# Second half of a two-block layer on one core: the first query of each tile from raw residual transposes by halves, root and shift part put on the scores, seven rows' sums ahead of head one's query

## The chip, the cores and the metric

One core of one Trainium2 chip runs the whole program. The metric is device time in microseconds (us) of one launch. Three runs of the kernel before gave 1253.6, 1255.67 and 1258.91.

## What is computed

The reference is a hybrid layer (convolution, attention and state space branches, then a gated feed-forward) followed by a second block; 256 tokens of width 1024, float32. The change lies at the join of the second block's attention and its expert stage (PEER). Cut to what matters, with its own names:

```python
x = x + g1 * mixed                                   # last attention residual
h2 = rmsnorm(x, norm2_g) * (1.0 + sc2) + sh2
q = h2 @ peer_wq                                     # 8 heads, 2 x 128 a head
s = einsum('chpk,pnk->chpn', q, sub_keys)            # 2 lists of 128 scores a head
sv, si = top_k(s, 16)
cand = sv[:, :, 0, :, None] + sv[:, :, 1, None, :]   # 256 candidates
top_v, top_pos = top_k(cand, 16)
gate = softmax(top_v)
act = gelu(einsum('cd,chkd->chk', h2, expert_u[eid]))
y = einsum('chk,chkd->cd', gate * act, expert_v[eid])
x = x + g2 * y
return rmsnorm(x, final_g)
```

## The kernel before, in words

Tokens are two tiles of 128. All engines' programs are written out by hand and joined by semaphores; each engine issues strictly in the order of its program, so where an instruction waits, all behind it on that engine wait. TensorE (PE) multiplies, VectorE (DVE), ScalarE (ACT) and GpSimd (POOL) do the rest; SP and POOL issue DMAs. Float32 products take four passes; up to the second block's `v2` they are split into three products of rounded halves (`mm3`), whose high part ACT makes (L1169) and whose low part DVE (L1651) and POOL (L1481) make in `split_lo`.

The weights come as units of 1 MB: `wo2` (output projection, units 1 and 3 the pooling half, 0 and 2 the attention half; `wo2_part`, L968) and `wq` (one a head). `hT_part(2)` and `tile_transposes(2, ...)` (L778) start the second block; the modulation vectors `modT` (norm scale 80:88, shift 72:80) are ready before that, from sums over 1-column matmuls (L460). `broadcast_half` (L567) spreads a diagonal over all partitions by a matmul, ACT copies the half out (`half_copy`, L1179).

Tile 0 of the last attention residual is done first. PE: `wo2` products for tile 0 (`wo2_first`), then two of tile 1's four, then `transposes_of(0)` (L992) of the normalised x, `first_query(0)` (L1013) chunk by chunk as ACT delivers `hT` (`hT_tile`, L1156, scale and shift put on), `first_scores(0)` (L1019), the rest of tile 1's products, broadcasts 3 (scale row) and 4 (shift row), `query_tile(1, 0)` (L1002, head one for tile 0), and then tile 1's transposes, first query and scores. DVE: gate product (L1985), addition to x (L1988), mean (L1993), reciprocal (L1997), normalising (L1999). ACT: square (L1357), root (L1359), `hT_tile`, and copies of the query (L1364) and of the scores (L1367).

DVE then routes: `route_first_eight` (L2054 to L2085) gives eight indices for tile 0, `route_keys` and `route_pairs` the rest (L2019 to L2115), `less_maximum` (L2127) ends a half head. `scale` and `shift` (L2157) turn the normalised tile into h2 for the dot products.

The expert stage is 256 steps n (head, tile, rank). POOL issues one indirect DMA a step (L1531): 128 rows of 8 KB, u and v of the chosen expert for each token, into one of up to 17 buffers. `ROW_JOINS` says from which step a buffer joins (10 to 17 are weights' places that a head's query has to leave first), `ROW_BEFORE` which step's buffer is taken otherwise: the step waits until PE has summed that one (`row_used`). DVE's `dot_product(n)` (L2148) multiplies u with h2; ACT's `weigh(n)` is gelu, gate and a diagonal (L1393, L1396, L1400); PE's `expert_sums` (L1070) is two matmuls of 512 columns with that diagonal, four records of the trace. Between them stand the queries of heads 1 to 7 (`head_query`, L480) after `ROWS_BEFORE_QUERY[h]` sums and their scores (`sub_scores`, L1049) four or six sums later.

## Time and profile before

| | |
|---|---|
| runs | 1253.6, 1255.67, 1258.91 us |
| the profiled execution | 1258.82 us, its span 1257.1 us |
| PE busy | 1117.8 us, 89% |
| DVE, ACT, POOL busy | 68%, 38%, 37% |
| granted PE clock, mean | 0.964 of 2.4 GHz |
| moved by DMA | 413.08 MB, mean 329 GB/s |

Times in the views are counted from the span's start. In a row of a timeline the first number is the start, the second the duration; x is the number of instructions merged into it; what stands in brackets is how long the engine was idle before it and who released it. A merged row can last longer than to the next row's start, since the modelled tail of a matmul overlaps the next one.

### The profile page before, as it was taken

Reading aid. Unit: us, or ns where it says so; the run is one execution under the profiler, and the core shown is the slowest. Engines: PE = TensorE matmul, PEld = TensorE weight load, DVE = VectorE, ACT = ScalarE, POOL = GpSimd, SP = SyncE. Lnnn points to the kernel's source line nnn. Section 1 sums busy time; section 2 is a strip of 40 time slices with the busy share of each in tenths; the row PEclk is TensorE's granted clock in tenths of the full one; section 3 lists DMA queues with packets and bytes.
Section 4 is the critical chain, followed back from the end, with each engine's and each line's share of the span. In section 5 each row is a group of like instructions: output and inputs, shape, how many; then the busy total and the mean of one; then the engine's idle time right before and its main releaser. Section 6 shows DMA issues by size and latency. Waiting matters only on the chain.

```text
span 1257.1 us, 14837 instructions
## 1 busy us (share of the span) xinstructions
PE 1117.8 (89%) x4750; PEld 732.8 (58%) x4750; DVE 856.9 (68%) x1919; ACT 480.1 (38%) x1110; POOL 470.9 (37%) x355
## 2 busy tenths in 40 slices
...
GB/s 380 258 213 238 272 268 190 212 234 168 288 276 277 329 292 142 170 291 75 411 422 419 421 421 420 422 421 421 422 422 421 421 421 422 420 421 422 421 422 158
DMA packets 57230, 413.08 MB, mean 329 GB/s; under 512 B 6480, under 2 KB 6480, under 8 KB 7120
## 3 DMA queue, kind: packets, MB, share of 16 engines
...
HBM read 411.26 MB, written 1.05 MB: 328 GB/s over the span
## 4 chain that ended last, share of the span: by engine, by line
PE 57%; DMA 28%; DVE 8%; ACT 4%; issue 2%; SPq 0%; POOL 0%; ACTq 0%; DVEq 0%
PE ps L1070 15%; DMA ring<-in_experts,idx 9%; DMA areaB<-in_experts,idx 8%; PE ps L493 6%; PE ps L495 6%; PE ps L494 6%; PE ps L534 5%; PE ps L480 3%; DMA small<-in_experts,idx 3%; DMA spare<-in_experts,idx 3%; DMA hT<-in_experts,idx 3%; PE ps L752 2%; PE ps L598 2%; PE ps L968 2%; DMA areaB<-in_mod_w 2%
## 5 line engine op out<-in xcount | busy, mean ns | idle before, releaser
L1393 ACT ACTIVATE act<-now 128x1 f32<-128x1 f32 x256 | 50.9, 199 | 266.9 <-DVE now L2148 265.0
L1070 PE MATMUL ps<-areaB,mod_sum 128*128 128x512 f32 x248 | 122.4, 623 | 24.0 <-ACT mod_sum L1400 23.9
L1640 DVE SCALAR_TENSOR_TENSOR mod_sum<-mod_ring,cols,mod_sum 128x256 f32<-128x256 f32 x294 | 123.4, 496 | 0.0
L1481 POOL TENSOR_TENSOR w_lo<-ring,w_hi 128x512 fp32r<-128x512 f32 x41 | 100.0, 2455 | 59.4 <-ACT w_hi L1169 59.3
L1531 POOL DMA_INDIRECT areaB<-in_experts,idx x62 | 70.4, 1135 | 129.6 <-DVE idx L2085 61.5
L1070 PE MATMUL ps<-ring,mod_sum 128*128 128x512 f32 x204 | 100.7, 628 | 16.0 <-ACT mod_sum L1400 16.0
L1400 ACT ACTIVATE mod_sum<-small,act 128x128 f32<-128x128 f32 x256 | 102.8, 401 | 23.5 <-ACT act L1396 0.4
L1651 DVE TENSOR_TENSOR w_lo<-ring,w_hi 128x1536 fp32r<-128x1536 f32 x41 | 85.5, 2107 | 30.5 <-ACT w_hi L1169 30.5
L2148 DVE CUSTOM_DVE_ANT_0 areaB<-areaB,xn 128x1024 f32<-128x1024 f32 x62 | 75.5, 1224 | 43.0 <-DMA areaB<-in_experts,idx 42.7
L1070 PEld LDWEIGHTS ps<-areaB,mod_sum 128*128 128x128 f32 x248 | 45.4, 194 | 95.2 <-ACT mod_sum L1400 52.6
L493 PE MATMUL ps<-hT_h,w_lo 128*128 128x256 f32 x352 | 99.4, 282 | 0.8 <-DVE hid_l L1881 0.8
L495 PE MATMUL ps<-hT_h,w_hi 128*128 128x256 f32 x352 | 99.6, 283 | 0.0
L1169 ACT ACTIVATE w_hi<-ring 128x2048 fp32r<-128x2048 f32 x41 | 78.4, 1912 | 53.7 <-DMA ring<-in_stream 30.9
L494 PE MATMUL ps<-hT_l,w_hi 128*128 128x256 f32 x352 | 98.6, 280 | 0.0
L1070 PE MATMUL ps<-gate_area,mod_sum 128*128 128x512 f32 x168 | 83.0, 625 | 15.8 <-ACT mod_sum L1400 15.8
L1461 POOL TENSOR_TENSOR front_lo<-ring,front_hi 128x1024 fp32r<-128x1024 f32 x19 | 61.4, 3235 | 85.1 <-ACT front_hi L1175 85.1
L2148 DVE CUSTOM_DVE_ANT_0 ring<-ring,xn 128x1024 f32<-128x1024 f32 x51 | 62.0, 1224 | 34.9 <-DMA ring<-in_experts,idx 34.7
L1396 ACT ACTIVATE act<-act,gate_buf 128x1 f32<-128x1 f32 x256 | 75.4, 295 | 24.2 <-ACT act L1393 0.7
L1070 PEld LDWEIGHTS ps<-ring,mod_sum 128*128 128x128 f32 x204 | 39.7, 202 | 74.2 <-issue 40.0
L1070 PE MATMUL ps<-mod_ring,mod_sum 128*128 128x512 f32 x128 | 64.5, 628 | 14.7 <-ACT mod_sum L1400 14.7
L1531 POOL DMA_INDIRECT ring<-in_experts,idx x51 | 55.1, 1080 | 54.1 <-PE ps L1070 49.9
L2148 DVE CUSTOM_DVE_ANT_0 gate_area<-gate_area,xn 128x1024 f32<-128x1024 f32 x42 | 51.3, 1225 | 32.2 <-DMA gate_area<-in_experts,idx 32.2
...
## 6 DMA issues: line engine op xcount, KB each, us to landing
...
```

Of the source, the lines that this page charges most:

```text
L493: mm(o, lhs[1], rhs[0], start=start, stop=False, **kw)
L494: mm(o, lhs[0], rhs[1], start=False, stop=False, **kw)
L495: return mm(o, lhs[0], rhs[0], start=False, stop=stop, **kw)
L1070: last = mm(ps[:, B3 + 2 * t + b, :], spread_w[n // FEW % 2][:, n % FEW, :], row[ROW_OF[n]][:, D + 512 * b:D + 512 * b + 512], start=first ...
L1169: A(w_hi[u % RING], slot[u % RING], ACT.Identity).then_inc(hi_ready, 1)
L1396: step(A(weight, weight, ACT.Identity, scale=gate_h[h % 2][:, t, n % TOPK:n % TOPK + 1]))
L1400: A(spread_w[n // FEW % 2][:, n % FEW, :], c_("ident"), ACT.Identity, scale=weight)\
L1481: nc.gpsimd.tensor_tensor(w_lo[s][:, HALF:], slot[s][:, HALF:], w_hi[s][:, HALF:].bitcast(F32), ALU.subtract).then_inc(lo_pool, 1)
L1531: pool.indirect_dma_start(row[ROW_OF[n]], None, experts, bass.IndirectOffsetOnAxis(ap=idx[:, n:n + 1], axis=0))\
L1640: ins = V.scalar_tensor_tensor(out=o[n], in0=w, scalar=vec[:, k:k + 1], in1=o[n], op0=ALU.mult, op1=ALU.add)
L1651: V.tensor_tensor(w_lo[s][:, 0:HALF], slot[s][:, 0:HALF], w_hi[s][:, 0:HALF].bitcast(F32), ALU.subtract).then_inc(lo_dve, 1)
L2148: V.tensor_tensor_reduce(u, u, xn[:, t, :], 1.0, 0.0, ALU.mult, ALU.add, now[n // FEW % 4][:, n % FEW:n % FEW + 1]).then_inc(dot_done, 1)
```

## The change

- Tile 0's `wo2` products are ordered by unit, so that the first half of the residual is released before the second; the residual is done by halves.
- The first query of each tile is computed from transposes of x itself, not normalised (`raw_transposes`); ACT's copies put on the norm's scale alone (`raw_copies`). The root is one factor per token and the shift adds one vector to every query, so both go onto the scores: DVE's new `first_scores` multiplies by the reciprocal root and adds `shift_part`.
- `shift_part` is computed upstream: 16 one-column matmuls of `wq` 0 with the shift ahead of `tile_transposes(2, 0)`, three small DVE steps, one broadcast matmul of 256 columns. `wq` 0 is therefore loaded earlier, from POOL's queue.
- The normalised transposes and `hT_tile` remain, for the other heads: tile 0's behind two of tile 1's products, tile 1's behind sum 3. `query_tile` is gone; head one's query is whole, behind seven sums instead of half of it behind four. `ROW_JOINS`, `ROWS_BEFORE_QUERY` and the places of head one's routing follow.
- Tile 0's squares are summed by DVE, tile 1's by ACT. Two tables are loaded by hand.

```diff
-ROWS_BEFORE_QUERY = {1: 4, 2: 10, 3: 18, 4: 29, 5: 40, 6: 52, 7: 64}
-ROW_JOINS = {13: (9, 1), 20: (10, 2), 30: (11, 3), 42: (12, 4), 54: (13, 5), 66: (14, 6), 79: (15, 7), 80: (16, 7)}
+ROWS_BEFORE_QUERY = {1: 7, 2: 14, 3: 18, 4: 29, 5: 40, 6: 52, 7: 64}
+ROW_JOINS = {16: (9, 1), 24: (10, 2), 30: (11, 3), 42: (12, 4), 54: (13, 5), 66: (14, 6), 79: (15, 7), 80: (16, 7)}
...
+def last_bank(t, k):
+    return (1, BX)[k // 4] if t else B3 + 2 * (k // 4)
...
+w = arrived("wq", 0)
+pe.wait_ge(mod_read, MOD_EARLY // 2 + 3)
+pe.wait_ge(row_ready, 4)
+for b in range(2):
+    for k in range(KC):
+        at = (b * KC + k) * P
+        last = mm(ps[:, BX, b:b + 1], w[:, at:at + P], modT[:, 72 + k:73 + k], start=(k == 0),
+                  stop=(k == KC - 1))
+last.then_inc(shift_mm, 1)
...
 token_part("u2", 1, 1, 1).then_inc(unit_done, 1)
...
 token_part("v2", 0, 1, BX).then_inc(unit_done, 1)
 att_transposes(0)
+pe.wait_ge(shift_step, 2)
+mm(ps[:, B3, 0:T], c_("ones"), shift_part[:, :], start=True, stop=True).then_inc(shift_mm, 1)
 pe.wait_ge(pool_ev, 1)
...
+pe.wait_ge(shift_step, 3)
 wo2_part(1, 0)
 att_values(0)
 att_transposes(1)
 pe.wait_ge(at_pT, 1)
 wo2_part(3, 0)
 att_values(1)
-for j in (0, 2):
-    wo2_part(j, 0, (0, 1))
+wo2_part(0, 0, (0, 1))
 pe.wait_ge(at_o, 2)
-for j in (0, 2):
-    last = wo2_part(j, 0, (2, 3))
-last.then_inc(wo2_first, 1)
-wo2_part(1, 1).then_inc(unit_done, 1)
-wo2_part(3, 1).then_inc(unit_done, 1)
+wo2_part(0, 0, (2, 3)).then_inc(wo2_first, 1)
+wo2_part(2, 0).then_inc(wo2_first, 1)
 def transposes_of(t):
     pe.wait_ge(xn_ready, NT * 3 + t + 1)
     for k in range(KC):
-        last = nc.tensor.transpose(ps[:, B3 + t + 2 * (k // 4), (k % 4) * P:(k % 4 + 1) * P],
+        last = nc.tensor.transpose(ps[:, last_bank(t, k), (k % 4) * P:(k % 4 + 1) * P],
                                    xn[:, t, k * P:(k + 1) * P], c_("ident"))
         if k % 4 == 3:
             last.then_inc(x_T, 2)
-def query_tile(h, t):
...
-for b in range(2):
-    for k in range(KC):
-        if b == 0:
-            pe.wait_ge(hT_act, HT_LAST + KC * t + k + 1)
+for k in ks:
+    pe.wait_ge(raw_hT, KC * t + k + 1)
+    for b in range(2):
         at = (b * KC + k) * P
         last = mm(ps[:, 0, b * T + t * P:b * T + (t + 1) * P], w[:, at:at + P],
-                  hT[:, k, t * P:(t + 1) * P], start=(k == 0), stop=(k == KC - 1))
+                  hT[:, k, t * P:(t + 1) * P], start=(k == 0 and b == 0), stop=(k == KC - 1),
+                  skip_group_check=True)
 return last
...
-transposes_of(0)
-first_query(0).then_inc(q_first_mm, 1)
+raw_transposes(0, 0)
+first_query(0, range(1))
+raw_transposes(0, 1)
+first_query(0, range(1, KC)).then_inc(q_first_mm, 1)
 pe.wait_ge(q_first, 1)
 first_scores(0).then_inc(s_first_mm, 1)
+wo2_part(1, 1).then_inc(unit_done, 1)
+broadcast_half(3, 0)
+wo2_part(3, 1).then_inc(unit_done, 1)
+broadcast_half(3, 1)
+transposes_of(0)
 wo2_part(0, 1).then_inc(unit_done, 1)
-broadcast_half(3, 0)
+broadcast_half(4, 0)
 wo2_part(2, 1).then_inc(unit_done, 1)
-broadcast_half(3, 1)
-broadcast_half(4, 0)
+raw_transposes(1, 0)
 broadcast_half(4, 1)
-query_tile(1, 0)
-transposes_of(1)
+raw_transposes(1, 1)
 first_query(1).then_inc(unit_done, 1)
 pe.wait_ge(evac, 32)
...
+w = arrived("wq", h)
 if h == 1:
-    query_tile(1, 1).then_inc(unit_done, 1)
-    return
-w = arrived("wq", h)
-if h >= 2:
+    pe.wait_ge(hT_act, HT_LAST + 2 * KC)
+else:
     pe.wait_ge(evac, 31 + h - 1)
 gemm_T(w, h % 2, hT).then_inc(unit_done, 1)
...
 n = ROWS_BEFORE_QUERY[h]
+if h == 1:
+    expert_sums(0, 4)
+    transposes_of(1)
+    done = 4
 expert_sums(done, n)
...
-def residual_root(t):
-    act.wait_ge(res_done, 1 + t)
-    A(xn[:, t, :], x_sb[:, t, :], ACT.Square, accum_out=stat[:, 8 + t:9 + t]).then_inc(sq_sum, 1)
-    act.wait_ge(mean_sq, 2 + t)
-    A(stat[:, 42 + t:43 + t], stat[:, 58 + t:59 + t], ACT.Sqrt).then_inc(root, 1)
-residual_root(0)
+def raw_copies(t, half):
+    act.wait_ge(col_ready, 15)
+    act.wait_ge(raw_T, 2 * t + half + 1)
+    for k in range(4 * half, 4 * half + 4):
+        A(hT[:, k, t * P:(t + 1) * P], ps[:, B3 + t + 2 * half, (k % 4) * P:(k % 4 + 1) * P], ACT.Identity,
+          scale=cols[:, 48 + k:49 + k]).then_inc(raw_hT, 1)
+def first_query_copy(t):
+    A(cut(qh[:, 0, :], 0, 2, T)[:, :, t * P:(t + 1) * P], cut(ps[:, 0, :], 0, 2, T)[:, :, t * P:(t + 1) * P],
+      ACT.Identity).then_inc(evac if t else q_first, 1)
+raw_copies(0, 0)
+raw_copies(0, 1)
+act.wait_ge(mean_sq, 2)
+A(stat[:, 42:43], stat[:, 58:59], ACT.Sqrt).then_inc(root, 1)
+act.wait_ge(q_first_mm, 1)
+first_query_copy(0)
+row_copy(3, scale_row)
 hT_tile(0)
-act.wait_ge(q_first_mm, 1)
-A(cut(qh[:, 0, :], 0, 2, T)[:, :, 0:P], cut(ps[:, 0, :], 0, 2, T)[:, :, 0:P], ACT.Identity)\
-    .then_inc(q_first, 1)
-act.wait_ge(s_first_mm, 1)
-A(score[0][:, 0:T], ps[:, BM, 0:T], ACT.Identity).then_inc(s_first, 1)
-row_copy(3, scale_row)
-row_copy(4, shift_row)
 def score_copy(h):
     act.wait_ge(s_mm, h + 1)
...
         .then_inc(spread_ready, 1)
-residual_root(1)
 gate_exp(0)
-hT_tile(1)
-weigh(0)
+A(stat[:, 46:47], c_("ones", 0, 1), ACT.Sqrt)
+half_copy(4, 0, shift_row[0])
+raw_copies(1, 0)
+half_copy(4, 1, shift_row[1])
+raw_copies(1, 1)
+A(xn[:, 1, :], x_sb[:, 1, :], ACT.Square, accum_out=stat[:, 9:10]).then_inc(sq_sum, 1)
+act.wait_ge(mean_sq, 3)
+A(stat[:, 43:44], stat[:, 59:60], ACT.Sqrt).then_inc(root, 1)
+A(stat[:, 46:47], c_("ones", 0, 1), ACT.Gelu)
 act.wait_ge(unit_done, DONE("wq", 0))
-A(cut(qh[:, 0, :], 0, 2, T)[:, :, P:T], cut(ps[:, 0, :], 0, 2, T)[:, :, P:T], ACT.Identity).then_inc(evac, 1)
-act.wait_ge(s_mm, 1)
-A(score[0][:, T:2 * T], ps[:, BM, T:2 * T], ACT.Identity).then_inc(s_ready, 1)
+first_query_copy(1)
 for n in range(EXPERTS_EACH):
-    if n:
-        weigh(n)
+    weigh(n)
+    if n == 3:
+        hT_tile(1)
...
 pool.dma_start(cut(areaA, 4096, 2048), band).then_inc(band_in, 16)
-for u in range(AT["dn", PAIRS - 1], AT["qk2", 2]):
-    split_lo(u)
+split_lo(AT["dn", PAIRS - 1])
+split_lo(AT["qk2", 0])
+pool.wait_ge(mod_summed, MODS - 1)
+pool.dma_start(query_w[0], stream[AT["wq", 0]]).then_inc(query_arrived(0)[0], 16)
+split_lo(AT["qk2", 1])
...
 spread(2, modT[:, 64:72])
+dve.wait_ge(shift_mm, 1)
+V.tensor_copy(dtb[:, 0:2], ps[:, BX, 0:2]).then_inc(shift_step, 1)
+dve.wait_ge(shift_step, 1)
+step(V.tensor_scalar(shift_part[:, 0:P], c_("keys", 0, P), dtb[:, 0:1], None, ALU.mult))
+V.tensor_scalar(shift_part[:, P:T], c_("keys", P, T), dtb[:, 1:2], None, ALU.mult).then_inc(shift_step, 1)
...
     att_weights(b)
+dve.wait_ge(shift_mm, 2)
+V.tensor_copy(shift_part[:, :], ps[:, B3, 0:T]).then_inc(shift_step, 1)
 dve.wait_ge(col_ready, 13)
 spread(3, modT[:, 80:88])
 spread(4, modT[:, 72:80])
-def last_attention_residual(t):
+def last_attention_residual(t, n):
+    half = slice(512 * n, 512 * n + 512)
     if t == 0:
-        dve.wait_ge(row_ready, 6)
-        dve.wait_ge(wo2_first, 1)
+        dve.wait_ge(wo2_first, n + 1)
     else:
-        dve.wait_ge(unit_done, DONE("wo2", 2))
-    for n in range(2):
-        step(V.tensor_tensor(xn[:, t, 512 * n:512 * n + 512], ps[:, B3 + 2 * n + t, :],
-                             gate_row[:, 512 * n:512 * n + 512], ALU.mult))
+        dve.wait_ge(unit_done, DONE("wo2", 2 * n))
+    step(V.tensor_tensor(xn[:, t, half], ps[:, B3 + 2 * n + t, :], gate_row[:, half], ALU.mult))
     step.wait()
-    V.tensor_tensor(x_sb[:, t, :], x_sb[:, t, :], xn[:, t, :], ALU.add).then_inc(res_done, 1)
-def last_norm(t):
-    dve.wait_ge(sq_sum, 3 + t)
+    V.tensor_tensor(x_sb[:, t, half], x_sb[:, t, half], xn[:, t, half], ALU.add).then_inc(x_first, 1)
+def last_mean(t):
     V.tensor_scalar(stat[:, 58 + t:59 + t], stat[:, 8 + t:9 + t], 1.0 / D, EPS, ALU.mult, ALU.add)\
         .then_inc(mean_sq, 1)
+def last_norm(t):
     dve.wait_ge(root, 2 + t)
     r = stat[:, 42 + t:43 + t]
     step(V.reciprocal(r, r))
     step.wait()
     V.tensor_scalar(xn[:, t, :], x_sb[:, t, :], r, None, ALU.mult).then_inc(xn_ready, 1)
-last_attention_residual(0)
+def first_scores(t):
+    V.scalar_tensor_tensor(out=score[0][:, t * T:(t + 1) * T], in0=ps[:, BM, t * T:(t + 1) * T],
+                           scalar=stat[:, 42 + t:43 + t], in1=shift_part[:, :], op0=ALU.mult, op1=ALU.add)\
+        .then_inc(s_ready if t else s_first, 1)
+dve.wait_ge(row_ready, 6)
+last_attention_residual(0, 0)
+last_attention_residual(0, 1)
+dve.wait_ge(x_first, 2)
+step(V.tensor_tensor_reduce(xn[:, 0, :], x_sb[:, 0, :], x_sb[:, 0, :], 1.0, 0.0, ALU.mult, ALU.add,
+                            stat[:, 8:9]))
+step.wait()
+last_mean(0)
 last_norm(0)
+dve.wait_ge(s_first_mm, 1)
+first_scores(0)
...
 less_maximum(0)
-last_attention_residual(1)
 scale(0)
-last_norm(1)
+last_attention_residual(1, 0)
+last_attention_residual(1, 1)
 shift(0)
 dot_product(0)
 normalise_gates(0)
+dve.wait_ge(sq_sum, 3)
+last_mean(1)
+last_norm(1)
 for n in range(1, 8):
     dot_product(n)
     if n == 4:
+        dve.wait_ge(s_mm, 1)
+        first_scores(1)
         route_keys(0, 1)
...
     shift(1)
 if h < HEADS - 1:
-    at = (14, 17, 20, 23) if h == 0 else (3, 7, 11, 15)
+    at = (17, 19, 22, 25) if h == 0 else (3, 7, 11, 15)
```

## Rows read from the trace of the kernel before

**Rows 1.** The page, bytes moved by DMA in 40 equal slices of the span.

```profile
GB/s 380 258 213 238 272 268 190 212 234 168 288 276 277 329 292 142 170 291 75 411 422 419 421 421 420 422 421 421 422 422 421 421 421 422 420 421 422 421 422 158
```

**Rows 2.** The chain that ended last, 560 to 640: start us, us, what.

```profile
566.31 13.93 PE ps L968 x32
...
580.24 0.45 PE ps L992 x4
...
581.38 4.64 PE ps L1013 x32
...
587.22 0.39 ACT areaA L1367
...
611.74 7.08 PE ps L1070 x16
```

**Rows 3.** Timeline of POOL, 585 to 700: gathers 0 and 29.

```profile
592.37 0.99 POOL L1531 DMA_INDIRECT areaB<-in_experts,idx  x1 [61.50 <-DVE idx L2085]
...
664.88 0.98 POOL L1531 DMA_INDIRECT mod_ring<-in_experts,idx  x1 [7.93 <-PE ps L1070]
```

**Rows 4.** Windows: length, busy us of PE, PEld, DVE, ACT, POOL, PEclk, DMA, GB/s.

```profile
64.00:66.00 2.00, 2.00 (x6) 1.59 (x5) 1.97 (x5) 0.00 (x0) 0.49 (x1) 0.52 0.21 82
...
590.00:600.00 10.00, 8.44 (x24) 3.71 (x23) 9.42 (x43) 2.23 (x4) 5.80 (x7) 1.00 0.57 201
...
594.00:595.00 1.00, 1.00 (x4) 0.46 (x3) 0.97 (x5) 0.00 (x0) 0.70 (x2) 1.00 0.96 205
```

**Rows 5.** Timeline of PE, 579 to 680.

```profile
599.36 3.73 PE L1002 MATMUL ps<-hT,mod_ring 128*128 128x128 f32 x32
...
633.43 7.07 PE L480 MATMUL ps<-hT,gate_area 128*128 128x256 f32 x32
...
664.45 1.88 PE L1070 MATMUL ps<-areaB,mod_sum 128*128 128x512 f32 x4
```

**Rows 6.** Timeline of DVE, 500 to 640.

```profile
510.14 1.76 DVE L1651 TENSOR_TENSOR w_lo<-ring,w_hi 128x1536 fp32r<-128x1536 f32 x1 [3.87 <-ACT w_hi L1169]
...
573.48 1.29 DVE L1985 TENSOR_TENSOR xn<-ps,gate_row 128x512 f32<-128x512 f32 x2 [10.85 <-PE ps L968]
...
599.24 0.17 DVE L2127 TENSOR_TENSOR gate_buf<-small 128x16 f32<-128x16 f32 x1
...
605.76 1.22 DVE L2148 CUSTOM_DVE_ANT_0 areaB<-areaB,xn 128x1024 f32<-128x1024 f32 x1
...
632.71 1.22 DVE L2148 CUSTOM_DVE_ANT_0 mod_ring<-mod_ring,xn 128x1024 f32<-128x1024 f32 x1 [0.73 <-DMA mod_ring<-in_experts,idx]
```

**Rows 7.** Timeline of ACT, 550 to 660.

```profile
580.78 2.90 ACT L1156 ACTIVATE hT<-ps,cols 128x128 f32<-128x128 f32 x8 [3.14 <-PE ps L992]
...
603.56 1.28 ACT L1385 ACT_TABLE_LOAD   x1
...
614.18 0.19 ACT L1393 ACTIVATE act<-now 128x1 f32<-128x1 f32 x1
...
615.09 0.19 ACT L1393 ACTIVATE act<-now 128x1 f32<-128x1 f32 x1
```

**Rows 8.** Timeline of PE, around its idle stretches and narrow matmuls.

```profile
59.98 3.63 PE L621 MATMUL ps<-small,hT 128*128 128x8 f32 x32
...
478.38 1.05 PE L460 MATMUL ps<-small,mod_sum 128*128 128x1 f32 x8 [1.63 <-DVE mod_sum L1640]
...
493.02 3.68 PE L778 MATMUL ps<-small,xn 128*128 128x128 f32 x16 [5.43 <-DVE xn L1591]
...
809.13 3.78 PE L1070 MATMUL ps<-hT,mod_sum 128*128 128x512 f32 x4 [4.66 <-ACT mod_sum L1400]
...
857.70 1.98 PE L1070 MATMUL ps<-areaA,mod_sum 128*128 128x512 f32 x4 [2.58 <-ACT mod_sum L1400]
...
1031.53 3.78 PE L1070 MATMUL ps<-areaA,mod_sum 128*128 128x512 f32 x4 [4.10 <-ACT mod_sum L1400]
...
1132.14 3.52 PE L1070 MATMUL ps<-gate_area,mod_sum 128*128 128x512 f32 x4 [4.48 <-ACT mod_sum L1400]
```

More of the change, by code:

```diff
@@ L219, in query_arrived @@
         def query_arrived(h):
+            if h == 0:
+                return first_query_in, 16
             return mod_early_in[h], 32 if h >= 2 else 16 * ((MOD_SP - MOD_EARLY) // 2 + 2)
@@ L281, in build @@
         idx = sb("idx", NT * SLOTS, U32)
+        shift_part = sb("shift_part", T)
         gate_buf, now_buf, act_buf = sb("gate_buf", 2 * NT * TOPK), sb("now", 4 * FEW), sb("act", 4 * FEW)
@@ L327, in build @@
                                                                sem("s_first_mm"), sem("s_first"))
+        x_first, raw_T, raw_hT = sem("x_first"), sem("raw_T"), sem("raw_hT")
+        first_query_in = sem("first_query_in")
+        shift_mm, shift_step = sem("shift_mm"), sem("shift_step")
         top_v, top_exp, idx_ready = sem("top_v"), sem("top_exp"), sem("idx_ready")
@@ L937, in _ @@
             token_part("u2", 1, 1, 1).then_inc(unit_done, 1)
+            pe.wait_ge(shift_step, 1)
             broadcast_half(2, 0)
@@ L995, in transposes_of, with raw_transposes, first_query @@
                         last.then_inc(x_T, 2)
-            def query_tile(h, t):
-                w = arrived("wq", h)
-                for b in range(2):
-                    for k in range(KC):
-                        at = (b * KC + k) * P
-                        last = mm(ps[:, h % 2, b * T + t * P:b * T + (t + 1) * P], w[:, at:at + P],
-                                  hT[:, k, t * P:(t + 1) * P], start=(k == 0), stop=(k == KC - 1))
-                return last
-            def first_query(t):
+            def raw_transposes(t, half):
+                pe.wait_ge(x_first, 2 * t + half + 1)
+                for k in range(4 * half, 4 * half + 4):
+                    last = nc.tensor.transpose(ps[:, B3 + t + 2 * half, (k % 4) * P:(k % 4 + 1) * P],
+                                               x_sb[:, t, k * P:(k + 1) * P], c_("ident"))
+                last.then_inc(raw_T, 1)
+            def first_query(t, ks=range(KC)):
                 w = arrived("wq", 0)
-                for b in range(2):
-                    for k in range(KC):
-                        if b == 0:
-                            pe.wait_ge(hT_act, HT_LAST + KC * t + k + 1)
+                for k in ks:
+                    pe.wait_ge(raw_hT, KC * t + k + 1)
+                    for b in range(2):
                         at = (b * KC + k) * P
                         last = mm(ps[:, 0, b * T + t * P:b * T + (t + 1) * P], w[:, at:at + P],
-                                  hT[:, k, t * P:(t + 1) * P], start=(k == 0), stop=(k == KC - 1))
+                                  hT[:, k, t * P:(t + 1) * P], start=(k == 0 and b == 0), stop=(k == KC - 1),
+                                  skip_group_check=True)
                 return last
```

16 lines of the change are left out of this document (7 added, 9 removed).

## The prediction, on record before the changed kernel ran

> **What bounds the kernel now.** I read the page's slices first. From about 600 us to the end the DMA queue moves 421 GB/s without a break, and the slice ahead of that moves 75 GB/s [rows 1]. That last stage is the 256 expert gathers, 128 rows of 8 KB each, so 1.05 MB / 421 GB/s = 2.49 us a gather. It can be shortened in two ways only: start it sooner, and never let it run dry.
>
> Second, the chain of waits [rows 2]. It runs through TensorE (PE): the last output products of tile 0 and then, already queued, those of tile 1 (32 records, 13.93 us), transposes, the first query, scores, a copy, top-8 on VectorE (DVE), the first index. The first gather is issued at 592.37 [rows 3] and its bytes begin at 594.0, 1.6 us later: the 590 to 600 window holds 2.0 MB where six full microseconds would hold 2.5, so 1.2 us are lost at the start [rows 4]. The last bytes of gather n therefore leave near 595.3 + 2.49 (n + 1).
>
> Third, who releases gathers. A buffer is free again when PE has summed the expert row in it, and from 611.74 PE has no idle time in the timeline until past 780. Gather 29 is the tight one: it takes the buffer of row 18, whose sum ends at 664.45 [rows 5]. It is issued at 664.88 [rows 3], so its bytes can start at 666.5; gather 28 ends at 595.3 + 72.2 = 667.5. **The margin is 1.0 us.** Later gathers I estimate the same way with 4.5 us or more (41, 53), growing after that. So the end moves by PE's lateness at row 18 less 1.0 us, as long as that stays above minus 7.3 us, the start's own gain below.
>
> **The start.** Tile 0's output products end when they did (same eight matmul pairs, 573.4). Before, DVE then does both halves, ScalarE (ACT) squares, DVE normalises, and PE, busy with tile 1's products until 580.2, transposes and queries. Now half 0 is released 3.4 us sooner, half 1 costs one product and one addition after 573.48, 0.65 us each (half of the 1.29 row [rows 6]): 574.8. Four transposes, 0.45 + 0.15: 575.4. One of eight chunks of the query is already done; 14 matmuls are left. The old first query took 4.64 us [rows 2] because each chunk waited for ACT (8 copies in 2.90 us [rows 7], then half the matmuls); the same 16 unpaced take 3.57 (3.73 with the tail [rows 5]), 0.22 each. In the new order a chunk is a pair, 0.45 us against 0.36 for its copy, so it is unpaced: 3.1 us, 578.6. From the query's end 586.02 to the copy at 587.22 is 1.2 us; the new step in that copy's place (DVE reads PSUM, times root, plus shift part) I take at the copy's 0.4 us, bounds 0.2 and 0.75 by the narrow and the 1024-wide DVE rows. Scores reach DVE at 579.9 instead of 587.22: **7.3 us sooner**. Normalising (DVE till 578.6) hides beside the query.
>
> **From there to the sums**, same durations. PE: two tile-1 products of 3.44 (a quarter of the 13.93 [rows 2]), two broadcasts of 0.86 (a quarter of a product's work), transposes of the normalised tile 0 (0.9), product, broadcast, product, ending 597.1. DVE ends the routing at 592.0 (599.24 less 7.3 [rows 6]), scales (1.29), does half 0 to 594.6, waits for the last product and ends half 1 at 598.55. ACT copies tile 0 till 592.0, does the exponential, and now loads two tables, Exp and Sqrt, of 1.28 each [rows 7], then broadcasts and raw copies; the last raw copies start at 599.75 and end 601.2. PE's query of tile 1: 599.1 to 602.7. But the query's copy stands behind more work on ACT: square 1.25, DVE's mean behind dot product 0 (shift waits for a broadcast half till 599.8, then 1.3 + 1.2 + 0.7), root, and a Gelu table of 1.28 — 604.8. Copy 0.39, scores 0.7, first weight: sums begin at **606.2 against 611.74**, 5.5 sooner. PE idles 2.5 us in it.
>
> **From the sums to row 18.** Added on PE: tile 1's transposes, 0.9; head one's query whole, 6.9 (the 7.07 row less tail [rows 5]) where half of it, 3.57, had been done before 611.74: 3.35. And a wait that is new: the transposes stand behind sum 3, ACT's eight copies of that tile stand behind weight 3 and ahead of weight 4, and sum 4 needs weight 4. PE gives ACT the first half 0.65 us after sum 3; copies 2.90; weight 4 another 1.0 (one weight per 0.91 [rows 7]); less the 0.9 of transposes: PE idles **3.7 us**. Behind it on PE stand sums 4 to 6, head one's query and all the rest; behind the copies on ACT stand weights 4 onwards. DVE is ahead there (dot products of 1.15 from 604.3) and loses nothing. Sum: -5.5 + 0.9 + 3.35 + 3.7 = +2.4 us at row 18.
>
> **The clock.** The timeline shows what such a gap does. After a gap of 4.10 us PE comes back at the lower level, 1.2 GHz: the sum takes 3.78 instead of 1.88 us, and the one behind it about 0.8 too long, 2.7 in all; after one of 4.48 the sum takes 3.52, 1.6 too long, and the next has the old pace [rows 8]. Every gap of 3.2 us or more behind 780 had a fall in it or just behind it (nine, the first ahead of 809.13, the last ahead of 1132.14 [rows 8]); of six between 2.5 and 3.0 three had, and the one ahead of 857.70 had none (1.98 us [rows 8]). So a fall at 3.7 is likely, price between nothing and 2.7, taken 2.2, the middle of the two rows. For the 2.5 us gap ahead of the sums I take nothing and keep 1.6 for the range.
>
> **End:** PE is 2.4 + 2.2 = 4.6 late at row 18, less 1.0 margin: +3.6 us. Checks on the way (they eat the 7.3 but don't decide): gather 13 now waits for sum 4, gather 16 for head one's query, near 630 + 2.2; both open holes of 1 to 3 us. Gather 24 waits for head two's query, just in time.
>
> **Costed at nothing.** Upstream, 16 one-column matmuls: eight records take 1.05 [rows 8], so 32 some 3.5 to 4.2 us, inside PE's 5.43 us idle ahead of 493.02. The earlier load of that weight goes on the POOL queue near 478.5 when DMA is idle, delays one POOL split by 0.9 us while DVE's two splits run to 483.4, and leaves SP's. Three small DVE steps, 0.7 us, ahead of a split whose successor waits 3.87 us [rows 6]; if PE wanted it sooner, at most 0.7 is lost. The 256-column broadcast, 0.43, lies before 1.3 us of PE idle. ACT loses two score copies, DVE gains them. Reordered routing of head one falls where DVE waits for rows to land, as at 632.71 [rows 6].
>
> The profiled execution took 1258.82 us (span 1257.1): it would be 1262.4. The median of the three runs, 1255.67, is 3.1 lower; from it the forecast is **1259.3 us**. I count 0.5%, 6.3 us, as what a measurement can tell.
>
> **Rivals.** (1) The clock survives the gap, or ACT's copies overlap more than I think. Without the fall +1.4, 1257.1; without the wait either, PE is 1.3 sooner at row 18, plus the margin -2.3: 1253.4. For it: 2.5 us gaps often pass. Against: order on ACT is strict. (2) The whole start gain reaches the end: 7.3 less, 1248.4. That needs gather 29 released by about 659, against PE's added 4.25 us of work. (3) Slower: the clock falls in both gaps and the second costs 2.7. PE is 2.4 + 1.6 + 2.7 = 6.7 late at row 18, the end +5.7, and with 0.7 of DVE steps upstream unhidden +6.4: 1262.1. It decides from PE being over 7.3 us late at row 18. (4) Upstream the clock stays up: the narrow matmuls fill the idle 5.43 us, the 16 transposes at 493.02 take 1.8 instead of 3.68 and the first query matmuls there save 0.3. All shifts 2 sooner: 1257.3. Against: in front of 64 us PE is busy with 32 eight-column matmuls for 3.63 us [rows 8] and the clock still falls to 0.52 right after [rows 4]. The Trainium skill (TensorE: Matmul & The Clock Gate, Part 1, "What's actually happening") says the gate follows how busy PE has been lately; read plainly, the filled gap would count as busy, and the sum would be that of rival 4. (5) The change doesn't do what it says: half queries wait on something and the first gather isn't earlier. Tile 1's products, now behind the query, then push all by up to 7: 1263 to 1266.
>
> **Chances.** Forecast 0.45 (1255 to 1262), rival (1) 0.22, (2) 0.04, (3) 0.15, (4) 0.10, (5) 0.04. The range 1251 to 1264 leaves out (2) and the ends of (3) and (5). Faster by over 0.5% is (2) and a tail of (1); slower is most of (3), (5) and a tail of the forecast.
>
> **What would show it.** First indirect DMA near 585, not 592. First sum near 606. A PE gap of 3.7 us behind sum 3 released by ACT, PEclk at 0.5 in it. DMA windows under 421 around 621 to 635 and 664 to 670. Gather 29 issued near 669.5. I am wrong if PE has no gap before sum 4, if DMA holds 421 from 590 on, or if the tight release is another gather.

## The result, and the profile after

The changed kernel takes 1259.55 us (median of 7 runs, 1258.06 to 1260.75), the kernel before 1254.78 in the same series (7 runs): ratio 1.0029, 95% interval 1.0017 to 1.0041. By the ratio, which isn't the quotient of the two medians, that is 3.6 us slower; the medians lie 4.8 apart. Both are under the 0.5% that the prediction counts as tellable; the forecast was 1259.3. The profiled execution took 1259.88, its span is 1258.2.

One thing has to be settled before two traces are subtracted. In this execution everything up to 485 us ran 2.4 us earlier than in the profiled execution of before (the last down product starts at 484.83, before at 487.19), in code that both share but for one earlier load. The thirteen traces scatter there from 482.85 to 487.91, and the two with the code of before lie at 487.19 and 482.87. So each trace is measured from that product, called *D* below.

Timeline of POOL after the change: gathers 0, 13, 16 and 29.

```profile
582.71 1.00 POOL L1570 DMA_INDIRECT areaB<-in_experts,idx  x1 [54.26 <-DVE idx L2146]
...
618.97 1.68 POOL L1570 DMA_INDIRECT ring<-in_experts,idx  x1 [5.90 <-PE ps L1092]
...
631.05 0.94 POOL L1570 DMA_INDIRECT mod_ring<-in_experts,idx  x1 [5.83 <-PE ps L489]
...
667.61 0.94 POOL L1570 DMA_INDIRECT mod_ring<-in_experts,idx  x1 [9.15 <-PE ps L1092]
```

Gather 0 comes 97.88 us after D, before 105.18 [rows 3]: 7.3 us sooner. Gather 29 comes 182.78 after D, before 177.69: 5.1 us later. Between them the start's gain is spent and 5.1 more. The timeline of PE over the same stretch says on what:

```profile
602.11 0.71 PE L1037 MATMUL ps<-small,areaA 128*128 128x128 f32 x4 [1.77 <-ACT areaA L1390]
603.03 7.11 PE L1092 MATMUL ps<-areaB,mod_sum 128*128 128x512 f32 x12 [0.20 <-ACT mod_sum L1431]
609.98 1.88 PE L1092 MATMUL ps<-ring,mod_sum 128*128 128x512 f32 x4
611.70 1.04 PE L1011 MATMUL ps<-small,xn 128*128 128x128 f32 x8
616.26 5.40 PE L1092 MATMUL ps<-ring,mod_sum 128*128 128x512 f32 x8 [3.52 <-ACT mod_sum L1431]
621.49 1.88 PE L1092 MATMUL ps<-spare,mod_sum 128*128 128x512 f32 x4
623.21 7.07 PE L489 MATMUL ps<-hT,mod_ring 128*128 128x256 f32 x32
...
665.46 1.88 PE L1092 MATMUL ps<-mod_ring,mod_sum 128*128 128x512 f32 x4
667.17 3.17 PE L1092 MATMUL ps<-areaB,mod_sum 128*128 128x512 f32 x7
```

The bracket behind a row is the idle time ahead of it. The same stretch in the kernel before, sums 0 to 2, the half query and sums 4 and 5:

```profile
611.58 5.53 PE L1070 MATMUL ps<-areaB,mod_sum 128*128 128x512 f32 x12
...
618.66 3.73 PE L1002 MATMUL ps<-hT,mod_ring 128*128 128x128 f32 x32
...
622.24 3.60 PE L1070 MATMUL ps<-ring,mod_sum 128*128 128x512 f32 x8
```

Counted from start to start of these rows, the first sum comes 118.20 us after D, against 124.39: 6.19 sooner. (The chain in [rows 2] counts the tail of the matmul ahead with it and has the first sum of before at 611.74.) Sums 0 to 3 then last 8.67 us (603.03 to 611.70) against 7.08: 1.59 lost. Tile 1's transposes and the wait behind them, with 3.52 us of idle time, take 4.56 (611.70 to 616.26), which are new. Sums 4 to 6 last 6.95 instead of 5.15, 1.80 lost, and head one's whole query takes 6.90 where the half took 3.58, 3.32 more. -6.19 + 1.59 + 4.56 + 1.80 + 3.32 = +5.08, which is what the traces differ by at the end of sum 18: 182.34 after D (667.17) against 177.26 (664.45 [rows 5]). The losses of 1.59 and 1.80 are TensorE at its lower level, as the windows show (length, busy us of PE, PEld, DVE, ACT, POOL, PEclk, DMA, GB/s):

```profile
602.00:604.00 2.00, 1.69 (x7) 1.02 (x8) 2.00 (x5) 1.73 (x8) 0.07 (x1) 1.00 1.00 422
604.00:606.00 2.00, 2.00 (x4) 0.96 (x3) 2.00 (x5) 1.52 (x5) 0.00 (x0) 0.50 1.03 430
...
614.00:616.00 2.00, 0.00 (x0) 0.00 (x0) 1.86 (x8) 1.87 (x7) 0.00 (x0) 1.00 0.98 385
```

PEclk, the granted clock, is 1.2 of 2.4 GHz at 0.50; here it falls behind the idle stretch, not in it: from 614 to 616 PE does nothing and 1.00 is still granted. Who holds PE up is seen on ACT:

```profile
612.39 2.90 ACT L1182 ACTIVATE hT<-ps,cols 128x128 f32<-128x128 f32 x8 [6.64 <-PE ps L1011]
```

These are the eight copies of tile 1 that stand between weights 3 and 4; weight 4 is made behind them, by 616.2. What PE's lateness does to the DMA queue, in windows of the same trace:

```profile
618.00:620.00 2.00, 2.00 (x3) 0.67 (x2) 2.00 (x4) 1.15 (x5) 1.03 (x1) 0.50 0.50 201
620.00:622.00 2.00, 2.00 (x5) 0.81 (x4) 2.00 (x3) 1.97 (x3) 0.72 (x2) 0.73 0.44 78
...
630.00:632.00 2.00, 2.00 (x7) 1.02 (x6) 0.59 (x3) 1.48 (x5) 0.94 (x1) 1.00 0.14 57
632.00:634.00 2.00, 2.00 (x6) 0.80 (x6) 1.97 (x5) 1.48 (x5) 1.22 (x2) 1.00 0.69 143
...
666.00:668.00 2.00, 2.00 (x6) 0.84 (x5) 1.90 (x7) 1.42 (x6) 0.39 (x1) 1.00 0.28 115
668.00:670.00 2.00, 2.00 (x6) 0.95 (x5) 1.97 (x7) 1.19 (x4) 1.70 (x2) 1.00 0.33 66
```

Three holes under the usual 420 GB/s, where the buffers of gathers 13, 16 and 29 come free late. The page's slices tell it at a glance: before, the stage ran at 411 to 422 from its first slice [rows 1]; now

```profile
GB/s 383 276 204 266 262 238 230 195 234 143 327 278 277 286 337 130 204 262 161 365 367 369 420 422 420 421 421 422 421 421 421 423 420 421 421 422 421 421 422 178
```

slice 18 carries 161 instead of 75, and slices 19 to 21 carry 365 to 369. The early start is given back as holes, and behind the last hole the queue never runs dry again.

### The profile page after: what moved, and what is told of

The parts are those of the page before. It is cut to its first block, busy times and chain, and to the rows that moved or that the text cites. A ratio compares the mean times of both kernels' runs of the same rounds, so it can differ in the third digit from the quotient of the medians.

```text
span 1258.2 us, 14906 instructions
## 1 busy us (share of the span) xinstructions
PE 1125.0 (89%) x4768; PEld 737.0 (59%) x4768; DVE 861.2 (68%) x1929; ACT 483.0 (38%) x1125; POOL 471.7 (37%) x356
## 4 chain that ended last, share of the span: by engine, by line
PE 57%; DMA 27%; DVE 8%; ACT 4%; issue 2%; POOL 0%; SPq 0%; DVEq 0%; ACTq 0%; POOLq 0%
PE ps L1092 15%; PE ps L502 6%; PE ps L504 6%; PE ps L503 6%; DMA areaB<-in_experts,idx 6%; DMA ring<-in_experts,idx 6%; PE ps L543 5%; PE ps L489 4%; DMA spare<-in_experts,idx 3%; DMA mod_ring<-in_experts,idx 3%; DMA hT<-in_experts,idx 3%; DMA small<-in_experts,idx 3%; PE ps L990 2%; PE ps L761 2%; DMA gate_area<-in_experts,idx 2%
## 5 line engine op out<-in xcount | busy, mean ns | idle before, releaser
L1092 PE MATMUL ps<-ring,mod_sum 128*128 128x512 f32 x204 | 104.5, 646 | 27.1 <-ACT mod_sum L1431 27.0
L1570 POOL DMA_INDIRECT areaB<-in_experts,idx x62 | 66.9, 1080 | 127.0 <-PE ps L1092 62.8
L1570 POOL DMA_INDIRECT ring<-in_experts,idx x51 | 59.0, 1157 | 67.6 <-PE ps L1092 59.6
```

Source lines behind the costliest of these rows:

```text
L1092: last = mm(ps[:, B3 + 2 * t + b, :], spread_w[n // FEW % 2][:, n % FEW, :], row[ROW_OF[n]][:, D + 512 * b:D + 512 * b + 512], start=first ...
L1570: pool.indirect_dma_start(row[ROW_OF[n]], None, experts, bass.IndirectOffsetOnAxis(ap=idx[:, n:n + 1], axis=0))\
```

## The experiments

The runs tell four theories apart. **Theory A**, the prediction's: the end is set by gather 29, whose buffer PE frees with sum 18; the change makes that sum late by the wait, the transposes, the whole query and falls of the clock. **B**: the moved buffer joins (gathers 13 and 16) cost it. **C**: the loss comes from upstream, the narrow shift matmuls and added steps. **D**: the early start itself hurts or helps, by what it collides with.

The experiments were timed in three series; each ratio is against the kernel before in its own series (28 to 35 runs of it).

| run | D to gather 0 | gather 0 to 29 | 29 to end | D to end | median us | ratio, 95% interval |
|---|---|---|---|---|---|---|
| before | 105.18 | 72.51 | 592.2 | 769.9 | 1254.78 | 1 |
| the change | 97.88 | 84.90 | 590.6 | 773.4 | 1259.55 | 1.0029 (1.0017–1.0041) |
| e1_copies_at_6 | 97.98 | 77.84 | 589.9 | 765.8 | 1253.54 | 0.9980 (0.9966–0.9995) |
| e2_fill_gap | 97.91 | 81.51 | 590.4 | 769.8 | 1258.58 | 1.0019 (1.0007–1.0030) |
| e3_late_gather | 105.63 | 77.59 | 589.8 | 773.0 | 1260.25 | 1.0028 (1.0015–1.0041) |
| e4_half_query | 97.92 | 77.09 | 590.4 | 765.4 | 1252.68 | 0.9970 (0.9958–0.9981) |
| e5_before_filled | 105.11 | 76.80 | 591.3 | 773.2 | 1258.42 | 1.0020 (1.0007–1.0032) |
| e6_late_gate_exp | 97.85 | 75.99 | 590.8 | 764.6 | 1252.63 | 0.9967 (0.9953–0.9980) |
| e7_wide_upstream | 97.06 | 76.00 | 590.6 | 763.7 | 1250.51 | 0.9948 (0.9931–0.9965) |
| e8_four_rows | 97.90 | 82.35 | 591.3 | 771.5 | 1259.96 | 1.0018 (1.0006–1.0030) |
| e9_change_wide | 97.05 | 84.90 | 589.8 | 771.7 | 1258.21 | 1.0029 (1.0019–1.0039) |
| e10_narrow_fill | 104.16 | 75.99 | 590.3 | 770.5 | 1256.76 | 1.0018 (1.0004–1.0033) |
| e11_three_wide | 98.25 | 76.01 | 591.1 | 765.3 | 1252.61 | 0.9977 (0.9964–0.9990) |

The middle columns are issue times in the one profiled execution of each, the fourth its span's end. All executions are of one core and scatter by some 2 to 4 us about their median. The ratio isn't the quotient of two medians: for `e8_four_rows` the medians give 1.0030 and the ratio is 1.0018, so differences of 0.001 between runs decide nothing. The experiments were executed 10 or 12 times each, `e7_wide_upstream` only 6 times and the change 7 times. A *filler* is a matmul whose result nobody reads.

### The copies moved, the gap filled, the start undone

`e1_copies_at_6`, on the change:

```diff
-                if n == 3:
+                if n == 6:
                     hT_tile(1)
```

> The changed kernel with ACT's copies of the normalised tile 1 behind weight 6 instead of weight 3, so that sums 4 to 6 don't wait for them. Theory A (the end is set by when PE has summed row 18, whose buffer gather 29 takes): the 3.5 us wait of PE ahead of sum 4 goes, and with it the fall of the clock there (1.8 us); row 18 is summed 5.3 us sooner than in the changed kernel. That kernel was 3.6 us above the one before (ratio 1.0029), so this one is 1.7 below it: ratio 0.9986, 1253 us. Theory B (the later joins of buffers, at steps 16 and 24, make the holes in the DMA stream, and the holes cost): the joins stay, the wait doesn't matter, ratio 1.003. Theory C (the steps upstream, narrow matmuls and the early weight load, cost it): ratio 1.003 too.

Measured 0.9980. The wait is gone from PE's timeline, and neither fall of the clock came:

```profile
602.22 0.71 PE L1037 MATMUL ps<-small,areaA 128*128 128x128 f32 x4 [1.77 <-ACT areaA L1390]
603.13 5.42 PE L1092 MATMUL ps<-areaB,mod_sum 128*128 128x512 f32 x12 [0.20 <-ACT mod_sum L1431]
608.39 1.88 PE L1092 MATMUL ps<-ring,mod_sum 128*128 128x512 f32 x4
610.11 1.04 PE L1011 MATMUL ps<-small,xn 128*128 128x128 f32 x8
610.98 3.60 PE L1092 MATMUL ps<-ring,mod_sum 128*128 128x512 f32 x8
614.41 1.88 PE L1092 MATMUL ps<-spare,mod_sum 128*128 128x512 f32 x4
616.17 7.14 PE L489 MATMUL ps<-hT,mod_ring 128*128 128x256 f32 x32
```

Gather 29 comes 7.06 us closer to gather 0 than in the change: the wait and the two falls make it up, 3.52, 1.7 (the row of sums 0 to 2 lasts 5.42 and not 7.11) and 1.8 (3.60 and not 5.40). The copies cost nothing at their new place, because only head one's query, behind sum 6, wants them. This one line turns the loss into a gain of 2.5 us by the ratio. The later joins and all that is upstream are as in the change, so theory B and theory C have nothing left to explain the loss with.

`e2_fill_gap` keeps the copies where the change has them and gives PE three fillers in the wait:

```diff
                     transposes_of(1)
+                    for _ in range(3):
+                        mm(ps[:, 0, :], c_("ones"), gate_row[:, 0:512], start=True, stop=True)
```

> The changed kernel with three idle-filling matmuls of 512 columns (2.6 us, written to a free bank, used by nobody) in PE's wait ahead of sum 4; the wait itself stays. It prices the fall of the clock alone. Theory A with the clock as forecast: PEclk stays at 1.0 behind the wait, sums 4 to 6 take 5.2 us instead of 6.95, row 18 is summed 1.8 us sooner, the end too: ratio 1.0015 to the kernel before. If the clock doesn't follow the filling, or the fall costs nothing at the end: 1.003. Theory B or C: 1.003.

Measured 1.0019. The timeline:

```profile
611.05 2.74 PE L1106 MATMUL ps<-gate_row,small 128*128 128x512 f32 x6
614.74 3.70 PE L1092 MATMUL ps<-ring,mod_sum 128*128 128x512 f32 x8 [0.95 <-ACT mod_sum L1433]
```

The wait still ends when weight 4 does, but the two sums behind it take 3.70 instead of 5.40. In this execution the first fall, among sums 0 to 2, was missing too, behind the same 1.77 us of idle time, so of the 3.39 us that gather 29 gained, about half belongs to the filler. In the trace, filling the wait takes back the second fall and not the wait; the intervals of this run and the change overlap.

`e3_late_gather` holds gather 0 back until the second index, as if the routing had not been advanced:

```diff
-                    pool.wait_ge(idx_ready, n // TOPK + 1 if n == 0 else n // TOPK + 2)
+                    pool.wait_ge(idx_ready, n // TOPK + 2)
```

> The changed kernel with the first gather held back until tile 0's whole routing is done, so it starts some 7.8 us later, near where it started before the change; nothing else moves. It asks what the earlier start is worth. Theory A: the holes ahead of gathers 13, 16 and 29 swallow it, gather 29 is still released by row 18, and the time stays that of the changed kernel: ratio 1.003, with holes only ahead of gather 29. Rival D (the stage is limited by DMA alone, every microsecond of start counts): 7.8 us more than the changed kernel, ratio 1.009.

Measured 1.0028, as the change. Gather 0 comes 7.75 us later after D, gather 29 only 0.44. The queue now carries 414 GB/s in the window where the change has 201:

```profile
618.00:620.00 2.00, 2.00 (x4) 0.87 (x3) 1.90 (x7) 0.59 (x2) 0.00 (x0) 0.50 1.00 414
...
668.00:670.00 2.00, 2.00 (x6) 0.84 (x5) 1.93 (x6) 1.44 (x5) 1.49 (x2) 1.00 0.31 49
```

The early holes are gone and the one ahead of gather 29 stands. B falls here too: with no hole at gathers 13 and 16 the end is the same. D falls both ways, as 7.75 us of start neither help nor hurt.

### Half the query ahead again, and the price put on the kernel before

`e4_half_query` is e1 with tile 0's half of head one's query taken ahead of the sums, as before the change; the banks are changed so that nothing collides:

```diff
             first_query(1).then_inc(unit_done, 1)
+            query_tile(0)
...
                 if h == 1:
-                    pe.wait_ge(hT_act, HT_LAST + 2 * KC)
+                    query_tile(1).then_inc(unit_done, 1)
+                    return
```

> The kernel of the first run here (copies behind weight 6), and head one's query for tile 0 is done again before the sums, behind tile 1's first query, where PE waits 1.8 us for a copy; tile 1's transposes go to another bank for it. Theory A: 3.57 us of matmuls, 1.8 of them beside that wait and 1.8 on the path; the clock's first fall (1.8 us) doesn't come; head one's query behind sum 6 is 3.35 us shorter. Row 18 is summed 3.35 us sooner than in the first run: 5 us below the kernel before, ratio 0.996, 1250 us. If something else sets the end once PE is that early (the DMA stream from the start, at most 7.3 us sooner than before), the gain stays above 0.994. Theory B: 1.003.

Measured 0.9970. The half fills the 1.77 us in which PE had waited for ACT's copy of the first query:

```profile
602.70 3.74 PE L1030 MATMUL ps<-hT,mod_ring 128*128 128x128 f32 x32
606.27 0.61 PE L1047 MATMUL ps<-small,areaA 128*128 128x128 f32 x4
...
623.19 1.88 PE L1103 MATMUL ps<-mT,mod_sum 128*128 128x512 f32 x4
626.43 1.98 PE L1103 MATMUL ps<-mod_ring,mod_sum 128*128 128x512 f32 x4 [1.37 <-ACT mod_sum L1442]
```

The sums start 1.17 us later after gather 0 than in e1 (21.49 against 20.32), the query between sums 6 and 7 is 3.41 shorter, and a wait of 1.37 is new, ahead of sum 8: 0.87 us gained by that, 0.75 at gather 29. In the wait ACT does tile 1's exponential of the gates behind weight 7, with a table load of 1.28 us on either side. The shorter query no longer hides it. Expected had been 3.35 us at row 18; 1.8 of them were for a first fall that e1's trace doesn't have, and the new wait wasn't foreseen. The intervals of e1 and e4 overlap.

`e5_before_filled` tests A where nothing of the change is present:

```diff
                 expert_sums(done, n)
+                if h == 1:
+                    for _ in range(4):
+                        mm(ps[:, 0, :], c_("ones"), gate_row[:, 0:512], start=True, stop=True)
                 head_query(h)
```

> The kernel before, with four idle-work matmuls of 128x512 on TensorE between sum 3 and head one's query, and nothing else changed. By the fillers of the run above (six records, 2.74 us) they take 3.65 us; the output is the reference's. Theory A (release of gather 29 by row 18's sum sets the end, margin 1.0 us): sums from row 4 on 3.65 later, gather 29 issued 3.65 later, end 2.65 later, ratio 1.002. A theory by which TensorE's lateness at row 18 is made up behind it: ratio 1.000.

Measured 1.0020, or 2.5 us.

```profile
600.19 1.09 PE L992 MATMUL ps<-small,xn 128*128 128x128 f32 x8 [1.49 <-DVE xn L2002]
601.55 5.47 PE L1013 MATMUL ps<-hT,mod_ring 128*128 128x128 f32 x32 [0.26 <-ACT hT L1159]
...
615.13 3.60 PE L1083 MATMUL ps<-gate_row,small 128*128 128x512 f32 x8
```

Gather 0 stands where it did in before (105.11), gather 29 is 4.29 us later behind it: 3.43 of fillers (615.13 to 618.56) and 0.85 of a fall of the clock behind the 1.49 us of idle time, where the query takes 5.47 instead of 4.62. The profiled execution of before had the idle time and not the fall. The span, from D, is 3.3 longer. So in before, lateness at row 18 is passed on to the end but for about 1 us.

`e8_four_rows` undoes the count of rows ahead of the queries, on the change:

```diff
-ROWS_BEFORE_QUERY = {1: 7, 2: 14, 3: 18, 4: 29, 5: 40, 6: 52, 7: 64}
+ROWS_BEFORE_QUERY = {1: 4, 2: 10, 3: 18, 4: 29, 5: 40, 6: 52, 7: 64}
```

> The changed kernel, with four and ten rows' sums ahead of the queries of heads one and two, as before the change, in place of seven and fourteen. Theory A: the wait for the copies of tile 1 now stands ahead of head one's query, some 2.2 us and not 3.5, since all eight copies are wanted but no weight; rows 13 and 16 are released later or sooner, but row 18's sum comes 1 us sooner at most: ratio 1.002 to 1.003, the same as the change. If the new count of rows were what made the change slow: ratio 1.000 or less.

Measured 1.0018. The wait stands ahead of the query, 2.70 us, and the query runs at the lower level:

```profile
612.05 1.04 PE L1011 MATMUL ps<-small,xn 128*128 128x128 f32 x8
615.79 8.83 PE L489 MATMUL ps<-hT,mod_ring 128*128 128x256 f32 x32 [2.70 <-ACT hT L1182]
```

Gather 29 is 2.55 us closer to gather 0 than in the change: 0.82 of wait, and the first fall, absent in this execution, 1.7. The intervals of this run and the change overlap, and it stays slower than before. The count of rows isn't what made the change slow.

### The exponential moved, and the clock upstream

`e6_late_gate_exp` is e4 with one more move:

```diff
-                if n == 7:
+                if n == 10:
                     gate_exp(1)
```

> The half-query version, with tile 1's exponential of the gates (two table loads, 2.56 us) taken from behind weight 7 to behind weight 10. Theory A: the 1.37 us wait of TensorE ahead of sum 8 goes, sum 18 and gather 29 are 1.4 us sooner than in the half-query version, ratio 0.9955 to 0.996. If the wait only moves to a sum behind row 10, or if gather 29's margin is used up by another gather: the same as the half-query version, 0.997.

Measured 0.9967. The wait of 1.37 is gone and gather 29 gains 1.10 on gather 0, where 1.4 was expected; the ratios, 0.9970 and 0.9967, can't tell the two apart, and 0.9955 to 0.996 was not reached.

`e7_wide_upstream` is e6 with six fillers of 256 columns among the 16 narrow ones that make the shift part (L885; 32 records):

```diff
                               stop=(k == KC - 1))
+                    if k % 3 == 1:
+                        mm(ps[:, 0, 0:256], c_("ones"), w[:, 0:256], start=True, stop=True)
             last.then_inc(shift_mm, 1)
```

> The version of the run before, with six idle-work matmuls of 256 columns set between the narrow shift matmuls upstream (0.43 us each at full clock, 2.6 us in all; 1.41 of it was idle). If TensorE's clock counts only such wide work: it stays up, the 16 transposes behind take 1.9 instead of 3.67 us, less 1.2 us by which they start later: 0.6 us sooner in all, ratio 0.0005 below the run before. If it falls all the same: transposes 3.67 us and up to 2.5 us later, ratio 0.001 to 0.002 above the run before.

Measured 0.9948, the lowest ratio, from 6 executions. What the change itself shows at this place, narrow matmuls and the transposes behind them:

```profile
485.06 4.19 PE L885 MATMUL ps<-modT,mod_ring 128*128 128x1 f32 x32
490.66 3.67 PE L787 MATMUL ps<-small,xn 128*128 128x128 f32 x16 [1.41 <-DVE xn L1630]
```

and e7, the last two of its groups and the same transposes:

```profile
493.20 0.72 PE L885 MATMUL ps<-modT,mod_ring 128*128 128x1 f32 x6
493.79 0.68 PE L888 MATMUL ps<-mod_ring,small 128*128 128x256 f32 x2
494.30 1.91 PE L787 MATMUL ps<-small,xn 128*128 128x128 f32 x16
```

In the change the clock falls while the narrow matmuls still run: from 488 to 489 PE is busy for 1.00 of 1.00 us at a PEclk of 0.50. In e7 it stays at 1.00 and the transposes take 1.91 us instead of 3.67, starting 0.56 later against the narrow ones' start (6.16 instead of 5.60). Gather 0 is 0.8 us sooner than in e6, and the rest of the 1.2 that the transposes end sooner isn't seen there. The ratio of the two runs differs by more, 0.0019, but their intervals overlap.

`e9_change_wide` puts the same edit into the change, with nothing of e4 and e6.

> The changed kernel itself with the six wide idle-work matmuls among the narrow ones upstream, as in the run before, and nothing else. If the clock upstream is worth what the trace of that run showed (transposes 1.91 us in place of 3.67, starting 0.56 later): everything behind is 1.2 to 1.3 us sooner than in the change, the wait of 3.5 us and the falls of the clock behind the first sums stay, ratio about 1.002 against 1.003 for the change. If what is saved upstream is eaten by the next wait: 1.003.

Transposes 1.91 us again, gather 0 again 0.83 sooner, gather 0 to 29 unchanged to the hundredth (84.90): wait and both falls are there. Measured 1.0029, equal to the change, where about 1.002 was expected; 0.8 us is 0.0007, less than the intervals. So the traces give the gain of the wide fillers as 0.8 us, twice, and the times neither confirm nor refute it.

`e10_narrow_fill`, e6 with 18 more one-column matmuls at the same three k in place of the wide ones:

```diff
+                    if k % 3 == 1:
+                        for m in range(3):
+                            mm(ps[:, 0, 0:1], w[:, 128 * m:128 * m + 128], modT[:, 72:73], start=True, stop=True)
```

> The version with the late exponential, with 18 more one-column matmuls upstream (0.13 us each, 2.4 us in all) where the run before had six wide ones. TensorE is then without idle time as with the wide ones, and only their width is missing. If width is what holds the clock: it falls, the 16 transposes take 3.6 us, ratio 0.997 to 0.998. If it was the closed gap that held it: transposes 1.9 us, ratio 0.995.

Measured 1.0018. In its windows PE is busy for 2.00 us of every 2.00, and the granted clock falls:

```profile
486.00:488.00 2.00, 2.00 (x21) 2.00 (x20) 1.59 (x6) 1.67 (x7) 0.00 (x0) 1.00 0.07 29
488.00:490.00 2.00, 2.00 (x13) 2.00 (x12) 1.84 (x5) 1.83 (x7) 0.00 (x0) 0.57 0.03 8
490.00:492.00 2.00, 2.00 (x11) 2.00 (x11) 1.31 (x3) 1.91 (x3) 0.00 (x0) 0.50 0.00 0
```

Against six wide ones in e7:

```profile
490.00:492.00 2.00, 2.00 (x16) 1.90 (x15) 1.59 (x5) 1.83 (x7) 0.00 (x0) 1.00 0.14 57
492.00:494.00 2.00, 2.00 (x17) 1.92 (x16) 1.77 (x6) 1.91 (x6) 0.00 (x0) 1.00 0.03 8
```

The narrow ones, at half the clock, take 1.42 us for six instead of 0.81, the transposes are late and slow (3.65), and gather 0 is 6.3 us later than in e6: the ratio rises by 0.0051, 6.4 us. The expectation had the fall and not the price. Each matmul is two records, so the 18 take 4.0 us even at the full clock (six records in 0.67, from start to start) and not 2.4, and at half the clock they too slow down.

`e11_three_wide` is e6 with three wide ones in place of six:

```diff
+                    if k in ((1, 6) if b else (3,)):
+                        mm(ps[:, 0, 0:256], c_("ones"), w[:, 0:256], start=True, stop=True)
```

> The version with the late exponential, with three of the six wide matmuls upstream (1.3 us, about what TensorE idles there). If three hold the clock up too: transposes 1.9 us and not later than without, 1.8 us sooner in all, ratio 0.9950 or a little less, the fastest version. If three are too few: transposes 3.6 us, ratio 0.997.

The clock falls at 487.5 and the transposes take 3.65 us; gather 0 is 0.4 later than in e6. Measured 0.9977 against 0.9967, too close to tell apart. With three the clock fell, with six it did not.

## Why the prediction was right, and where it was off

**What bounds it** held. In all eleven runs and in the change, from the issue of gather 29 to the end pass 589.8 to 591.3 us, whatever came earlier; the end follows that release. Before has 592.2: its gather 29 waited in the queue for its turn. Against the others' mean of 590.5 that is a **margin of 1.7** (0.9 to 2.4 by single traces, 1.0 by e5), where the prediction had 1.0; with one trace of before it isn't known more closely.

**The start**: 7.3 us predicted, 7.30 measured, and as predicted worth nothing at the end (e3).

**From there to the sums**: predicted 5.5 sooner, measured 6.19. PE idles 1.77 us ahead of the scores and not 2.5, since DVE's shift of tile 0, on which mean, root and table load hang, began at 596.80, or 599.16 on before's clock, where the prediction had 599.8.

**The first clock fall** was the step that failed. I took nothing for it and kept 1.6 for the range; it cost 1.6 in this execution, or 1.7 against e1. Behind 1.77 us of idle time it came in the change and e9 and not in e1, e2 and e8; in e3 it came behind 2.23. What decides it from one execution to the next stays open.

**The wait**: 3.7 predicted, 3.52 of idle time measured, released by ACT's weight 4 behind the copies, as said; with the transposes, 4.6 predicted and 4.56 measured. **Its clock fall**: 2.2 predicted, 1.8 measured. Its place was wrong: the prediction had PEclk at 0.5 in the gap, and 1.00 was granted all through 614 to 616. **The longer query**: 3.35 predicted, 3.32 measured.

**The sum at row 18**: predicted +4.6, measured +5.08. The 0.7 that the sums began sooner, the 1.6 of the first fall and the 0.4 too much for the second leave these +0.4; the larger margin takes that back: at the end +3.5 from D in the trace and +3.6 predicted. So the number is closer than its terms, as a fall left out, an earlier start and a larger margin cancelled; that is luck. So is the nearness of 1259.3 to the median of 1259.55, as the medians of the two kernels lie 4.8 apart and not 3.6. The profiled execution was forecast at 1262.4 and took 1259.88, as it was 2.4 us ahead of before's already at D. One reading of the rows was off: behind 780 the trace has five idle stretches between 2.5 and 3.0 us, not six, three of them with a fall; nothing in the sum rests on it.

**The holes** stood at 618 to 624, 630 to 634 and 666 to 670 us, where D came 2.4 us early; gather 29 was forecast near 669.5 and came at 667.61, 670.0 on before's clock.

**The rivals.** The wait and fall of rival 1 are what e1 takes away; the kernel with neither is 0.9980 of before, 1253.2 on the forecast's basis of 1255.67, where the rival said 1253.4. Rival 2 needed gather 29 by about 659 and got it at 670.0 on before's clock. Rival 3 had both falls in it, as it came, but it priced the second at 2.7 (measured 1.8), put 0.7 of unhidden steps upstream on top, which the start's 7.30 leaves no room for, and needed PE over 7.3 us late at row 18 (measured 5.08). **Rival 4** is refuted: the idle 5.43 us ahead of the transposes [rows 8] were filled by 4.19 us of narrow matmuls, and the transposes took 3.67, as before. The Trainium skill (TensorE: Matmul & The Clock Gate, Part 1, "What's actually happening") ties the gate to "how busy the PE has been recently"; e10 has PE busy in every row of the timeline there and the clock at 0.50, e7 has wide matmuls in the same place and 1.00. Read as the busy column of a profile, the sentence and these two traces don't agree, and the traces decide. Rival 5 fell at gather 0.
